# Sixteen gate columns computed beside the value columns of a tokens-on-partitions layer

## The edit

The 16 gate columns leave the layer list as `rows2` and become columns 256 to 271 of `wv`. The list then gives `wv` three slabs where it had two, and `rows2`'s slab is gone; the program still has 352 slabs. A slab of `wv` now holds three contraction steps of 272 columns. VectorE copies the 16 columns of each token block out of PSUM before it reads the values; TensorE turns them into two 8 x 512 rows by eight transposes ahead of `mqk`; ScalarE adds the two biases by one instruction each. Every group behind `rows2` has a number one lower, so default banks move by one.

```diff
-          ("wq", 8, 8, 0), ("wk", 2, 8, 0), ("wv", NT, 8, 2)]
+          ("wq", 8, 8, 0), ("wk", 2, 8, 0), ("wv", NT, 8, WV_TILES)]
-    a += [("mqk", 8, 8, 0), ("rows2", 1, 8, 0), ("mv0", NT, 8, 4), ...]
+    a += [("mqk", 8, 8, 0), ("mv0", NT, 8, 4), ...]
+        rows2_t = small[:, 0:64].rearrange("p (t c) -> p t c", t=NT)
+            def values_and_rows():
+                tile, g0 = START["wv"]
+                for i in range(DC):
+                    s, at = tile // SLAB + i // 3, i % 3 * WV_COLS
+                    if i % 3 == 0:
+                        pe.wait_ge(*split_of(s))
...
+                    for j in range(NT):
+                        if i == 0:
+                            wait_bank(g0 + j)
+                        out = psum[bank_of[g0 + j]][:, 0:WV_COLS]
...
+                        mm(out, a_h, hi, start=(i == 0), stop=False)
+                        mm(out, a_h, lo, start=False, stop=False)
+                        last = mm(out, a_l, hi, start=False, stop=(i == DC - 1))
...
+            def rows2_turn():
+                pe.wait_ge(sg_done, DC)
+                for n in range(2):
+                    for j in range(NT):
+                        last = tr(misc[1 - n][0:8, j * P:(j + 1) * P], rows2_t[:, j, 8 * n:8 * n + 8], ident[:, :])
+                last.then_inc(mrow_tr, 1)
-            dense_tokens("wv", 2)
+            values_and_rows()
             window()
...
+            rows2_turn()
             dense("mqk", u_hi, u_lo)
-            dense("rows2", u_hi, u_lo)
             dense_tokens("mv0", 4)
-            after_group("rows2")
+            act.wait_ge(mrow_tr, 1)
             act.wait_ge(mqk_conv, 8)
-            f(r_raw[0:40, :], out_bank("rows2")[0:40, :], ACT.Identity, bias=V("b_rows2")[0:40, :]).then_inc(r2_act, 1)
+            f(r_raw[0:8, :], misc[1][0:8, :], ACT.Identity, bias=V("b_rows2", 0)[0:8, :])
+            f(r_f[0:8, :], misc[0][0:8, :], ACT.Identity, bias=V("b_rows2", 1)[0:8, :]).then_inc(r2_act, 1)
...
-            act.wait_ge(mrow_tr, 1)
+            act.wait_ge(mrow_tr, 2)
...
                 dve.wait_ge(dense_done, group_of("wv", j))
+                v.tensor_copy(rows2_t[:, j, :], out_bank("wv", j)[:, 256:WV_COLS])
                 TT(wv[:, j, :], out_bank("wv", j)[:, 0:256], wvb[:, :], ALU.add).then_inc(wv_done, 1)
```

More of the change, by code:

```diff
@@ L47 @@
 PIECES = 40
+WV_TILES = 3
+WV_COLS = 272
 WSLOTS = 32
@@ L75, in dense_layers @@
     a += [("up1", 2 * FC, 8, 0), ("down1", 8, FC, 0),
-          ("wq", 8, 8, 0), ("wk", 2, 8, 0), ("wv", NT, 8, 2)]
+          ("wq", 8, 8, 0), ("wk", 2, 8, 0), ("wv", NT, 8, WV_TILES)]
     a += [(f"gate_w{m}", 1, 8, 0) for m in range(DC)] + [(f"proj_w{m}", 1, 8, 0) for m in range(DC)]
-    a += [("mqk", 8, 8, 0), ("rows2", 1, 8, 0), ("mv0", NT, 8, 4), ("mv1", NT, 8, 4), ("mo", 8, 8, 0)]
+    a += [("mqk", 8, 8, 0), ("mv0", NT, 8, 4), ("mv1", NT, 8, 4), ("mo", 8, 8, 0)]
     a.append(("gate_m0", 1, 8, 0))
@@ L192, in _vec_layout @@
                     ("ffn1", 8), ("mix2", 8), ("b_wq", 8), ("b_wk", 2), ("b_mqk", 8), ("b_mo", 8),
-                    ("b_rows2", 1), ("b_gate", 16), ("mconv", 32), ("head_norm", 8), ("ffn2", 8),
+                    ("b_rows2", 2), ("b_gate", 16), ("mconv", 32), ("head_norm", 8), ("ffn2", 8),
                     ("final", 8), ("a_log", 1), ("dt_bias", 1), ("sinks", 16), ("sub0", 2 * SUB)):
@@ L609, in build @@
         frees("mqk", mqk_lin, [m + 1 for m in range(8)])
-        frees("rows2", r2_act, [1])
         frees("mv0", mv_done, [3, 4, 5, 6])
@@ L715, in build @@
         bank_of[START["cmpk"][1]], bank_of[START["cmpv"][1]] = 3, 6
-        bank_of[START["rows2"][1]] = 5
         for name in ("up", "up1", "up2"):
@@ L1121, in dense_tokens @@
                         used(last, tile - 1)
+            def values_and_rows():
[4 more added lines that the diff above has]
+                        pe.wait_ge(*split_of(s))
+                    hi, lo = (w[:, ring(s), :, :].rearrange("p a b -> p (a b)")[:, at:at + WV_COLS]
+                              for w in (w_hi, w_lo))
+                    for j in range(NT):
+                        if i == 0:
+                            wait_bank(g0 + j)
+                        out = psum[bank_of[g0 + j]][:, 0:WV_COLS]
+                        a_h, a_l = u_hi[:, i, j * P:(j + 1) * P], u_lo[:, i, j * P:(j + 1) * P]
+                        mm(out, a_h, hi, start=(i == 0), stop=False)
+                        mm(out, a_h, lo, start=False, stop=False)
+                        last = mm(out, a_l, hi, start=False, stop=(i == DC - 1))
+                        if i == DC - 1:
+                            last.then_inc(dense_done, 1)
+                    if i % 3 == 2:
+                        used(last, s * SLAB + SLAB - 1)
+            def rows2_turn():
[4 more added lines that the diff above has]
+                last.then_inc(mrow_tr, 1)
             def sum_most(name, dst):
@@ L2442, in turn_rows @@
                     act.dma_start(dst[hi:hi + ND], q_and_k[lo:lo + ND]).then_inc(swapped[c][0], 16)
-            after_group("rows2")
+            act.wait_ge(mrow_tr, 1)
             act.wait_ge(mqk_conv, 8)
-            f(r_raw[0:40, :], out_bank("rows2")[0:40, :], ACT.Identity, bias=V("b_rows2")[0:40, :]).then_inc(r2_act, 1)
+            f(r_raw[0:8, :], misc[1][0:8, :], ACT.Identity, bias=V("b_rows2", 0)[0:8, :])
+            f(r_f[0:8, :], misc[0][0:8, :], ACT.Identity, bias=V("b_rows2", 1)[0:8, :]).then_inc(r2_act, 1)
             act.wait_ge(r2_act, 1)
             f(r_i[0:8, :], r_raw[0:8, :], ACT.Tanh, scale=1.0 / 15.0).then_inc(r2_act, 1)
-            f(r_f[0:8, :], r_raw[32:40, :], ACT.Tanh, scale=1.0 / 15.0).then_inc(r2_act, 1)
+            f(r_f[0:8, :], r_f[0:8, :], ACT.Tanh, scale=1.0 / 15.0).then_inc(r2_act, 1)
             act.wait_ge(r2_act, 3)
@@ L3439, in layout @@
     worder = [(2 * p_ + s) * 4 + r for p_ in range(2) for r in range(4) for s in range(2)]
-    rows2 = np.concatenate([w2i[:, cut2[7]], zero(24), w2i[:, cut2[8]], zero(88)], 1)
     rowpick = lambda w, heads_: np.concatenate([w[64 * i:64 * i + 64] for i in heads_], 0)
@@ L3457, in layout @@
         "up2": pairs(one("ffn2_w_gate_2"), one("ffn2_w_up_2")), "down2": one("ffn2_w_down_2"),
-        "wq": pick(w2i[:, cut2[0]], worder), "wk": w2i[:, cut2[1]], "wv": w2i[:, cut2[2]],
-        "mqk": np.concatenate([w2i[:, cut2[3]], w2i[:, cut2[4]]], 1), "rows2": rows2,
+        "wq": pick(w2i[:, cut2[0]], worder), "wk": w2i[:, cut2[1]], "wv": np.concatenate([w2i[:, cut2[2]], w2i[:, cut2[7]], w2i[:, cut2[8]]], 1),
+        "mqk": np.concatenate([w2i[:, cut2[3]], w2i[:, cut2[4]]], 1),
         "mv0": w2i[:, cut2[5]][:, :512], "mv1": w2i[:, cut2[5]][:, 512:], "mo": w2i[:, cut2[6]],
@@ L3476, in layout @@
         w = mats[name]
+        if name == "wv":
+            for i in range(k):
+                slab = stream[at + i // 3 * SLAB:at + (i // 3 + 1) * SLAB].transpose(1, 0, 2).reshape(P, SLAB * P)
+                slab[:, i % 3 * WV_COLS:(i % 3 + 1) * WV_COLS] = w[i * P:(i + 1) * P]
+                stream[at + i // 3 * SLAB:at + (i // 3 + 1) * SLAB] = slab.reshape(P, SLAB, P).transpose(1, 0, 2)
+            continue
         b = w.reshape(k, P, w.shape[1] // P, P)
@@ L3510, in layout @@
     put("b_mo", cols(bi[cut2[6]]))
-    put("b_rows2", np.concatenate([bi[cut2[7]], np.zeros(24, np.float32), bi[cut2[8]]])[:, None])
+    put("b_rows2", np.stack([bi[cut2[7]], bi[cut2[8]]], 1))
     put("b_gate", cols(bi[cut2[9]]))
```

## The program it belongs to

```python
z = h @ w_in[l] + b_in[l]
a_q, a_k, a_v, m_q, m_k, m_v, m_o, m_i, m_f, g_pre = jnp.split(z, SPLIT_POINTS, axis=-1)
y_attn = sliding_window_attention(a_q, a_k, a_v, ...) @ w_proj_attn[l]
...
hm = mlstm_chunkwise(mq, mk, mv, softcap(m_i), softcap(m_f))
```

## The kernel as it stood

| what | value |
|---|---|
| median of 3 executions | 2146.22 us (2146.05 to 2146.76) |
| span of the profiled execution, first to last instruction | 2144.6 us |
| TensorE busy | 2122.6 us (99%) |
| VectorE, ScalarE, GpSimd busy | 1002.8, 942.4, 946.4 us (47%, 44%, 44%) |
| granted TensorE clock, mean | 0.999 of full speed |
| data moved | 200.68 MB, mean 94 GB/s |

### Profiler output for the unedited kernel

One profiled execution on the slowest core, in us unless ns is written; L12 is line 12 of the kernel. 1 busy time (PEld: TensorE's weight loads), 2 busy tenths in 40 slices (PEclk: granted clock), 3 DMA queues, 4 the chain that ended last, 5 costly groups with the idle time before them and its releaser, 6 DMA issues. The chain is left out here.

```text
span 2144.6 us, 29184 instructions
## 1 busy us (share of the span) xinstructions
PE 2122.6 (99%) x11584; PEld 1775.6 (83%) x11584; DVE 1002.8 (47%) x1821; ACT 942.4 (44%) x1630; POOL 946.4 (44%) x441
## 2 busy tenths in 40 slices
PE   9999999999999999999999999999999999999998
PEld 8788877787888888888888888778888888999986
DVE  7684555446655500563332124653744126776611
ACT  7835545545544422442223232662447235545521
POOL 4423322345544443654444344034524445766631
PEclk9999999999999999999999999999999999999999
DMA  4313321232333332222333323023332332333321
GB/s 179 98 50 112 110 69 50 98 113 85 104 94 97 115 102 88 89 89 94 95 97 99 98 89 112 21 79 100 108 89 62 107 93 85 99 103 113 117 92 49
DMA packets 56439, 200.68 MB, mean 94 GB/s; under 512 B 6640, under 2 KB 7536, under 8 KB 55920
## 3 DMA queue, kind: packets, MB, share of 16 engines
q1 hardware_dynamic: 52416, 188.77, 27.8%
q10 hardware_dynamic: 3888, 10.05, 1.4%
HBM read 194.60 MB, written 2.10 MB: 92 GB/s over the span
## 5 line engine op out<-in xcount | busy, mean ns | idle before, releaser
L880 POOL TENSOR_TENSOR w_lo<-raw,w_hi 128x1024 fp32r<-128x1024 f32 x313 | 768.1, 2466 | 1016.0 <-ACT w_hi L1759 988.1
L1759 ACT ACTIVATE w_hi<-raw 128x1024 fp32r<-128x1024 f32 x316 | 326.7, 1051 | 138.2 <-PE dense L1038 84.7
L1034 PE MATMUL dense<-u_hi,w_hi 128*128 128x512 f32 x608 | 237.3, 390 | 0.0
L1038 PE MATMUL dense<-u_hi,w_lo 128*128 128x512 f32 x608 | 236.6, 389 | 0.0
L1037 PE MATMUL dense<-u_lo,w_hi 128*128 128x512 f32 x584 | 227.2, 389 | 0.0
L1034 PE MATMUL dense<-a_hi,w_hi 128*128 128x512 f32 x400 | 156.0, 390 | 0.0
L1037 PE MATMUL dense<-a_lo,w_hi 128*128 128x512 f32 x400 | 155.6, 389 | 0.0
L1038 PE MATMUL dense<-a_hi,w_lo 128*128 128x512 f32 x400 | 155.6, 389 | 0.0
L1034 PE MATMUL misc<-u_hi,w_hi 128*128 128x512 f32 x368 | 143.5, 390 | 0.0
L1038 PE MATMUL misc<-u_hi,w_lo 128*128 128x512 f32 x368 | 143.2, 389 | 0.0
L1037 PE MATMUL misc<-u_lo,w_hi 128*128 128x512 f32 x360 | 140.1, 389 | 0.0
(11 more groups left out here) (571 smaller groups left out, 5004.7 us busy)
## 6 DMA issues: line engine op xcount, KB each, us to landing
raw<-in_weights SPq DMA_DIRECT2D x352, 512.0 KB, 3.5
h<-in_x SPq DMA_DIRECT2D x4, 512.0 KB, 6.7
alibi<-in_alibi ACTq DMA_DIRECT2D x1, 2048.0 KB, 8.4
h<-in_x ACTq DMA_DIRECT2D x2, 1024.0 KB, 7.1
out<-result SPq DMA_DIRECT2D x8, 256.0 KB, 2.2
p_raw<-in_p ACTq DMA_DIRECT2D x2, 512.0 KB, 3.2
hn<-mqk ACTq DMA_DIRECT2D x4, 256.0 KB, 4.0
mqk<-mqk ACTq DMA_DIRECT2D x4, 256.0 KB, 3.8
```

The costliest lines, as they stand in the source:

```text
L880: nc.gpsimd.tensor_tensor(w_lo[:, ring(s), :, :], raw[:, s % RAWS, :, :], w_hi[:, ring(s), :, :].bitcast(F32), ALU.subtract).then_inc(w_sp ...
L1034: first = mm(out, hi, x_hi, start=(i == 0), stop=False)
L1038: last = mm(out, lo, x_hi, start=False, stop=(i == k - 1))
L1759: f(w_hi[:, ring(s), :, :], raw[:, s % RAWS, :, :], ACT.Copy).then_inc(w_part, 1)
```

## Expected

TensorE's stream was taken to bound the kernel. Terms 0.64 + 0.2 + 0.9 + 0.6 + 0.45 = 2.8 us, plus 2.2 for the clock, made 5.0 us slower: 2151.2 us, own range 2149.2 to 2153.0 (with rivals 2146.0 to 2153.0).

## On the chip

About level: a run takes 0.22% more time than it did.

The changed kernel takes 2151.02 us (median of 11 runs, 2149.72 to 2153.5) against 2146.38 us before (11 runs, 2145.84 to 2146.76): a ratio of 1.0022, 95% interval 1.0015 to 1.003. It is 4.6 us slower, and the interval leaves out 1; the difference is just past the 0.2% (4.3 us) that the prediction set as its limit. The profiled execution took 2151.02 us with a span of 2149.2 us, so it stands at the median.

The account below looks back on a forecast made before the run.

Parts of the forecast that it names:

- The removed 5.44 us give nothing back: Between mv0 and mv1: VectorE's late read-out stalls TensorE some 6 us, so mv1 starts 0.6 us later than before.
- L3314 waits for the fifth split, L3317 for the sixth: VectorE's row chain during mv0: these operations wait for GpSimd's splits, to T = 25.0 and 27.85; L3314 near 3 us.
- The clock: At mv1, behind the stall: TensorE's granted clock falls to half, costing 2.2 us (bounds 0 and 3.2).
- wv's columns: The 96 matmuls of wv, 16 columns wider, cost 0.64 us more (bounds 0 and 10.2).
- The last rival: Wider wv runs at the pace of 512 columns, or a slab comes late to mv0; 2160.8 us, chance 0.05.
- The transposes: Eight transposes on TensorE ahead of mqk cost 0.9 us (bounds 0.67 and 1.2).
- VectorE's copies: Four copies between the groups of wv's read-out delay the window's start by 0.2 us (bounds 0 and 1.43).
- The bank at `up2`: At up2's start TensorE waits for out's last read-out with no matmul done instead of two: 0.45 us (bounds 0 and 0.9).
- L3314 slips through: L3314 does not wait for the fifth split; mv1 starts 2.3 us earlier than before, stall 3.2 us; 2146.1 us, chance 0.15.
- The clock holds: At the stall before mv1, TensorE's rest does not lower the clock; 2149.0 us, chance 0.24.
- No stall: VectorE reads mv0 in time, so all of the removed 5.44 us but 2.2 stay gained; 2143.0 us, chance 0.05.

Follow-up runs that it names:

- e2: Changed kernel plus one ScalarE wait that holds GpSimd's fifth and sixth splits back until VectorE has finished the row chain; 2146.42 us.
- e3: Changed kernel with two small VectorE instructions (column of ones, negated bias) moved from behind the row chain to ahead of it; 2149.32 us.
- e4: The kernel of e3 with the cast and subtraction that end the row chain also moved behind mv0's read-out on VectorE; 2143.68 us.
- e6: Kernel before the change, with only the VectorE reorder of e4 (two instructions ahead of the row chain, cast and subtraction behind mv0's read-out); 2146.31 us.
- e1: Changed kernel plus 24 throw-away matmuls between the row transposes and mv1, to keep TensorE at work during the stall; 2149.51 us.
- e7: The kernel of e4 with the PSUM banks of out's groups put back to those of the kernel before; 2143.34 us.
- e8: The kernel of e7 with four transposes of 40 columns for the eight of 8, and one bias activation for two; 2143.09 us.
- after: The changed kernel itself, with the gate columns in wv and no follow-up edit; 2151.02 us.

## Looking back

### Why the prediction was right

The forecast was 2151.2 us by a stall of VectorE behind GpSimd plus a fallen clock; 2151.02 came, by both. Its terms, one by one:

- **The removed 5.44 us give nothing back**: right. `mv1` started at T = 27.87 where 28.5 was forecast. That term (0.6 us) was -0.01: the splits began at T = 10.49, not 10.82, and six took 16.62 us, not 17.0. The mechanism is shown by e2 and e3, the price of the stall by e4, the need of the change for the gain by e6.
- **L3314 waits for the fifth split, L3317 for the sixth**: right (2.72 and 2.16 us). The Trainium skill (SBUF — State Buffer, Who interferes with whom) has the two engines lock each other out by order of issue, two-input operations and some copies, casts and scalar operations of VectorE among them. The traces agree for all three forms: 0.68 against 2.72 us for the subtraction, 0.41 against 2.60 for the cast, 0.13 against 2.16 for the scalar operation. They also agree on the order: in the kernel before, where the subtraction starts 0.11 us ahead of the fifth split, it takes its 0.68 us and the split 2.83; in e6, where no such operation stands beside that split, it takes 2.40.
- **The clock**: right in kind, 2.2 forecast, 2.60 measured (24.27 - 21.67), and given back by e1. The 2.2 was borrowed from the program's start; that it came so near is luck in part.
- **wv's columns**: 0.64 forecast, 0.57 measured: 11.96 us over 95 intervals are 0.1259 a matmul. The last rival is out; `mv0` follows `mqk` without a gap, so no slab was late.
- **The transposes**: 0.9 forecast, 0.92 measured (0.79 and the 0.13 by which the start of `mqk` behind them is slower).
- **VectorE's copies**: mis-sized, 0.2 forecast and 0.51 measured over the window. Half of that stands at its start, where the last read-out of `wv` ends 1.00 us behind the start of `wv`'s last matmul instead of 0.74, and TensorE's wait grew from 0.41 to 0.64 us. The other half builds up in small steps further on in the window; its cause is not shown.
- **The bank at `up2`**: 0.45 forecast; e7 gives 0.5 back. The end of the program lost 0.83 in all. The other 0.3 is a later wait, for VectorE's L2799, of 0.73 us against 0.37 before; it stays in e7 and e8, and its cause was not tried.

The terms were 5.0 us; the trace has 5.43, and 4.65 with the 0.78 by which its start was early. That the total came out within 0.2 us is in part luck: these offsets cancel. The range is not what its bounds add up to, either: the clock, the transposes and the copies at their bounds give 2148.6 to 2153.7 us, not 2149.2 to 2153.0; 2151.02 lies inside both.

**The rivals.** "L3314 slips through" fell with the 2.72 us. It also held that a stall of 3.2 us, shorter than the 5.1 us of rest behind which the clock fell at the program's end, would leave the clock alone. e3 is such a stall, and e2 one of 1.3 us: the clock fell in both, for some 1.6 us each. The same premise stands under "The clock holds" (a margin of 0.9 us between a rest that lowers the clock and one that does not). The runs show no such margin: the clock fell behind less, and in another stage it stayed behind more than e2's (last section). "No stall", 2143.0, is what e4 made of it by other means: 2143.68.

### What to carry to other kernels

Before taking work off the engine that bounds the kernel, look for what that work covers: here a chain on another engine used all 5.44 us, and the gain came only when its non-urgent end was put behind the step that TensorE waits for. A short VectorE operation of one of the three forms above, beside a busy GpSimd, costs what is left of GpSimd's instruction (0.13 us of work cost 2.16), so its place in the queue matters more than its size. And a stall of TensorE has to be priced with the slow matmuls that can follow it: 1.30 us of rest cost nearly 2.9 in e2's trace.

### What was not expected

**The clock does not need a long rest to fall, and does not always fall.** It fell for rests of 1.30 us (e2), 3.19 (e3) and 5.36 (after), in e2 and e3 only when TensorE was at work again. In an early stage that no edit touches, TensorE waits about 2 us for VectorE (`zc_lo`); there the clock fell in e1's profile, behind 1.89 us, but not in e3's, behind 2.12. The rows are e1's timeline and windows, then e3's:

```profile
221.68 0.33 PE L1443 MATMUL dense<-w_hi,zc_hi 128*64 128x256 f32 x1 [1.89 <-DVE zc_lo L3057]
```
```profile
222.00:224.00 2.00, 2.00 (x17) 2.00 (x15) 2.00 (x3) 1.98 (x5) 0.00 (x0) 0.79 0.04 8
224.00:226.00 2.00, 2.00 (x11) 2.00 (x10) 1.37 (x4) 2.00 (x6) 0.00 (x0) 0.50 0.00 0
```
```profile
222.39 0.33 PE L1443 MATMUL dense<-w_hi,zc_hi 128*64 128x256 f32 x1 [2.12 <-DVE zc_lo L3055]
```
```profile
224.00:226.00 2.00, 2.00 (x20) 2.00 (x19) 2.00 (x4) 1.97 (x6) 0.00 (x0) 1.00 0.00 0
```

What decides it is open. That fall is most of why e1's profile reaches `wv` at 1331.30, the latest of ten profiles of the same code up to there; the other nine reach it from 1329.57 to 1330.62. A part of that spread stands at the very start: the first layer's matmuls begin at 7.29 us in after and at 7.90 in before. So stages had to be compared from `wv` on: the medians of e1 to e3 are 0.6 to 1.5 us higher, set against after's, than their stages say.
